# Retention heads: values and gate of a head by seven quarter products instead of eight

**Trace summary.** The page is one execution under the profiler, slowest core; times in us unless marked ns, Lnnn a source line. Parts: engine busy times, 40 slices in busy tenths (PEclk is TensorE's granted clock), DMA queues, the critical chain, the costliest instruction groups (busy, mean ns, idle before and its releaser), DMA issues.

```text
span 1862.6 us, 24027 instructions
## 1 busy us (share of the span) xinstructions
PE 1840.3 (99%) x9444; PEld 1569.4 (84%) x9444; DVE 1133.1 (61%) x1816; ACT 843.1 (45%) x1318; POOL 944.5 (51%) x407
## 2 busy tenths in 40 slices
PE   9999999999999999999999999999999999999998
PEld 7778889898888888888889898998888887888886
DVE  6987775775776333433565445457777766454546
ACT  5345343342354233332454545355666645443544
POOL 5673466475443434333448566574222327674755
PEclk9999999999999999999999999999999999999999
DMA  5222414424232222222243232403333332423221
GB/s 187 91 91 68 153 51 155 151 76 151 68 113 68 91 91 91 68 91 90 83 165 114 68 136 68 136 28 99 101 101 110 103 101 80 136 78 126 91 91 57
DMA packets 142764, 187.10 MB, mean 100 GB/s; under 512 B 4000, under 2 KB 102576, under 8 KB 142528
## 3 DMA queue, kind: packets, MB, share of 16 engines
q1 hardware_dynamic: 135392, 172.76, 28.1%
q10 hardware_dynamic: 7264, 12.86, 2.4%
HBM read 179.28 MB, written 6.33 MB: 100 GB/s over the span
## 4 chain that ended last, share of the span: by engine, by line
PE 80%; DVE 9%; ACT 3%; issue 1%; POOL 1%; DMA 0%; ACTq 0%; DVEq 0%
PE ps L688 26%; PE ps L690 26%; PE ps L689 26%; DVE ps L2066 1%; POOL w_lo L667 1%; ACT w_hi L1198 1%; DVE work L2408 1%; DVE diagonals L1734 1%; DVE xl L1760 0%; DVE probs_t_lo L2427 0%; PE ps L1077 0%; DVE work L2421 0%; PE ps L1011 0%; DVE work L2004 0%; DVE q_hi L2398 0%
## 5 line engine op out<-in xcount | busy, mean ns | idle before, releaser
L667 POOL TENSOR_TENSOR w_lo<-raw,w_hi 128x1024 fp32r<-128x1024 f32 x244 | 591.1, 2431 | 754.9 <-ACT w_hi L1198 754.9
L688 PE MATMUL ps<-xh,w_hi 128*128 128x512 f32 x1408 | 554.0, 393 | 4.9 <-DVE xl L1760 2.7
L690 PE MATMUL ps<-xh,w_lo 128*128 128x512 f32 x1408 | 548.2, 389 | 0.0
L689 PE MATMUL ps<-xl,w_hi 128*128 128x512 f32 x1408 | 548.2, 389 | 0.0
L1198 ACT ACTIVATE w_hi<-raw 128x1024 fp32r<-128x1024 f32 x262 | 273.2, 1057 | 427.9 <-PE ps L690 397.6
L688 PEld LDWEIGHTS ps<-xh,w_hi 128*128 128x128 f32 x1408 | 264.4, 188 | 64.4 <-issue 8.0
L689 PEld LDWEIGHTS ps<-xl,w_hi 128*128 128x128 f32 x1408 | 264.4, 188 | 55.3 <-issue 1.9
L690 PEld LDWEIGHTS ps<-xh,w_lo 128*128 128x128 f32 x1408 | 264.3, 188 | 55.3
L688 PE MATMUL ps<-hid_hi,w_hi 128*128 128x256 f32 (+1 forms) x688 | 228.3, 332 | 1.8 <-DVE hid_lo L2010 0.7
L690 PE MATMUL ps<-hid_hi,w_lo 128*128 128x256 f32 (+1 forms) x688 | 227.1, 330 | 0.0
L689 PE MATMUL ps<-hid_lo,w_hi 128*128 128x256 f32 (+1 forms) x688 | 227.0, 330 | 0.0
(11 more groups left out here) (272 smaller groups left out, 3095.8 us busy)
## 6 DMA issues: line engine op xcount, KB each, us to landing
raw<-in_mlp_w_dram SPq DMA_DIRECT2D x40, 1024.0 KB, 5.4
raw<-in_ret_w_in_dram SPq DMA_DIRECT2D x24, 1024.0 KB, 5.2
work<-in_mlp_w_dram SPq DMA_DIRECT2D x16, 1024.0 KB, 5.7
raw<-in_att_w_in_dram SPq DMA_DIRECT2D x12, 1024.0 KB, 5.5
raw<-in_w_gate_dram SPq DMA_DIRECT2D x11, 1024.0 KB, 5.3
raw<-in_w_up_dram SPq DMA_DIRECT2D x11, 1024.0 KB, 5.5
raw<-in_w_in_dram SPq DMA_DIRECT2D x9, 1024.0 KB, 5.1
raw<-in_ret_w_out_dram SPq DMA_DIRECT2D x8, 1024.0 KB, 5.1
```

The costliest lines, as they stand in the source:

```text
L667: nc.gpsimd.tensor_tensor(half_of(wl[:, b % 2, :], b, half), half_of(source, b, half), half_of(wh[:, b % 2, :], b, half).bitcast(F32), ALU ...
L688: nc.tensor.matmul(o, a[0], b[0], start=first, stop=False, skip_group_check=True)
L689: nc.tensor.matmul(o, a[0], b[1], start=False, stop=False, skip_group_check=True)
L690: return nc.tensor.matmul(o, a[1], b[0], start=False, stop=last, skip_group_check=True)
```

**Starting point.**

| | before |
|---|---|
| time, median of 3 | 1864.39 us |
| span of the profiled execution | 1862.6 us |
| PE busy (matmuls) | 1840.3 us, 99% |
| DVE (VectorE) busy | 1133.1 us, 61% |
| ACT (ScalarE) busy | 843.1 us, 45% |
| POOL (GpSimd) busy | 944.5 us, 51% |
| DMA, mean | 100 GB/s |
| granted PE clock | full in all 40 slices |
| chain that ended last | PE 80%, DVE 9%, ACT 3% |

**Reference program.**

```python
def _retention(h, w_in, gn_g, w_out):
    proj = h @ w_in                                  # 512 x 1024 @ 1024 x 6144
    q, k, v, g = jnp.split(proj, [1024, 2048, 4096], axis=-1)   # 4 heads: q, k of 256, v, g of 512
    q, k = _rope(q, pos), _rope(k, pos) * (RET_DK ** -0.5)
    ...                                              # decayed scores, o = scores @ v, head by head
    o = (o - mu) * lax.rsqrt(var + EPS) * gn_g       # over the 512 columns of a head
    y = jax.nn.silu(g) * o
    return y @ w_out                                 # 512 x 2048 @ 2048 x 1024
```

**Change tried.** Per head, values and gate (two column blocks of 512) are one product of 512 positions by 1024 by 1024, done Strassen-like in seven quarter products of 256 positions by 512 by 512: `h11, d1, h22, d2, d3, h21, d4`. Four of them (`d1, h22, d2, d3`) use sums of quarters of x (made once on VectorE, split in high and low, stored to HBM and fetched into three slots as needed), four use differences of weight quarters (d1, d3 on GpSimd, d2, d4 on VectorE, which also makes the low part of d2 and d4). VectorE adds up the products. The gate now lies positions on partitions, is applied before the transposes, and the group norm's gain after them. q and k of the next head move between d4 and the output blocks. The hardware loop is unrolled.

```diff
+HEAD_QUARTERS = ("h11", "d1", "h22", "d2", "d3", "h21", "d4")
+BY_VECTOR = ("t2", "t4", "d2", "d4")
...
 # gpsimd
+                if kind == "h11":
+                    for cut in (slice(0, 1024), slice(1024, 2048)):
+                        nc.gpsimd.tensor_tensor(first[:, cut], second[:, cut], first[:, cut], ALU.subtract).then_inc(d1_made, 1)
+                if kind == "h22":
+                    for cut in (slice(0, 1024), slice(1024, 2048)):
+                        nc.gpsimd.tensor_tensor(second[:, cut], fourth[:, cut], second[:, cut], ALU.subtract).then_inc(d3_made, 1)
...
 # tensor
-                        for n in range(3):
-                            unit_value(n)
...
+                    def head_quarter(kind, h):
+                        n0 = 2 * head_block("h11", h)
+                        w = weights(c.unit.n // 2 % 2, 512)
+                        for half in range(2):
+                            taken = {"h11": n0 - (1 if h else 2), "d1": n0, "h22": n0 + 3 + half, "d3": n0 + 7 + half, "d4": n0 + 9 + half}
+                            if kind in taken:
+                                pe.wait_ge(unit_taken, taken[kind])
...
+                            for k in range(4):
...
+                                mm = product(ps[:, bank, :], head_operand(kind, k, slice(P * half, P * (half + 1))), [t[:, k, :] for t in w],
+                                             kind in ("h11", "d1", "h21") and k == 0, kind in ("h22", "h21", "d4") and k == 3)
...
+                    first_units(order, double=True)
+                    spread()
+                    for h in range(RET_HEADS):
+                        more = h < RET_HEADS - 1
+                        head_quarter("h11", h)
+                        head_scores()
+                        for kind in ("d1", "h22", "d2", "d3"):
+                            head_quarter(kind, h)
+                        pe.wait_ge(pt_ready, c.next(pt_ready, 4))
+                        head_mix(h, (0, 1))
+                        if not more:
+                            head_mix(h, (2, 3))
+                        head_quarter("h21", h)
+                        if more:
+                            head_mix(h, (2, 3))
+                        head_quarter("d4", h)
+                        if more:
+                            unit8(X, fresh=1, bank=0)
+                            unit8(X, fresh=1, bank=1)
+                        head_turn()
+                        if more:
+                            unit8(X, fresh=2, bank=2)
+                            unit8(X, fresh=3, bank=3)
+                        unit4(H, 4, ready=hid_ready, fresh=2 if more else 0)
+                        for _ in range(3):
+                            unit4(H, 4)
...
 # vector
+                    def head(h, prepare=None):
+                        more = h < RET_HEADS - 1
+                        keep_product(0, sg[:, 0, :])
+                        keep_product(1, sg[:, 1, :])
+                        second_difference(h)
+                        score(h, 0)
+                        score(h, 1)
+                        score_lo(0)
+                        keep_product(2, sg[:, 2, :])
+                        keep_product(3, sg[:, 3, :])
+                        difference_lo("d2", h)
+                        score_lo(1)
+                        score(h, 2)
+                        score(h, 3)
+                        score_lo(2)
+                        score_lo(3)
+                        fourth_difference(h)
+                        if h == 0:
+                            scale_x(range(0, 4))
+                        dve.wait_ge(pt_ready, c.now(pt_ready))
+                        keep_product(2, third_added[0])
+                        keep_product(3, third_added[1])
+                        dve.wait_ge(*c.own())
+                        value_sum(0)
+                        value_sum(1)
...
+                    position_sum(0)
+                    position_sum(1)
+                    position_sum_lo(0)
+                    position_sum_lo(1)
+                    rope(qh, ql, 0)
+                    V.tensor_copy(ms, r1c).then_inc(to_curve, c.made(to_curve))
+                    refine_root()
+                    diagonals(rc2, spread=False)
+                    position_sum(2)
+                    position_sum(3)
+                    position_sum_lo(2)
+                    position_sum_lo(3)
+                    rope(kh, kl, 2, take_r1=True)
```

More of the change, by code:

```diff
@@ L96, with begins_of @@
 LAST_TILES = [4, 6, 5, 7, 0, 2, 1, 3]
+def begins_of(phases, f):
+    return sum(len(BLOCK_KINDS[g]) for g in phases[:phases.index(f)])
 def taps_after(u):
@@ L109, in __init__ @@
     def __init__(self):
-        self.n, self.turn, self.per = 0, None, 0
+        self.n = 0
     def value(self, off=0):
-        return self.n + off if self.turn is None else self.turn * self.per + (self.n + off)
+        return self.n + off
     def beyond(self, k):
-        return self.turn is not None or self.n > k
+        return self.n > k
 class Counts:
@@ L370, in build @@
         mix_ready = sem("mix_ready")
+        holder_landed = [sem(f"holder_landed{i}") for i in range(4)]
+        decay_landed = sem("decay_landed")
+        d1_made = sem("d1_made")
+        d2_made = sem("d2_made")
+        d3_made = sem("d3_made")
+        d4_made = sem("d4_made")
+        d_lo = sem("d_lo")
+        scaled_x = sem("scaled_x")
+        sum_made = sem("sum_made")
+        sum_hi = sem("sum_hi")
+        sum_lo = sem("sum_lo")
+        sums_stored = sem("sums_stored")
+        sum_landed = [sem(f"sum_landed{i}") for i in range(3)]
+        v_hi = sem("v_hi")
+        v_made = sem("v_made")
+        gate_made = sem("gate_made")
         turned_before_att = 4 * RET_HEADS if "ret" in phases else 0
@@ L403, in half_in_psum, with head_block, holder_of, landed @@
             return psum_half(half)
+        raws_before_ret = len([b for b in raw_blocks if b < begins_of(phases, "ret")])
+        def head_block(kind, h):
+            first = begins_of(phases, "ret")
+            if kind in HEAD_QUARTERS:
+                return first + 2 + 11 * h + HEAD_QUARTERS.index(kind)
+            if kind in ("q", "k"):
+                return first + "qk".index(kind) + (11 * (h - 1) + 9 if h else 0)
+            return first + 2 + 11 * h + (9 if h < RET_HEADS - 1 else 7) + ("o0", "o1").index(kind)
+        own_first = raws_before_ret % 2
+        roles = [(2, 3, own_first, 1 - own_first)]
+        for _ in range(1, RET_HEADS):
+            a, b, d, e = roles[-1]
+            roles.append((d, b, e, a))
+        def holder_of(name, h):
+            if name in ("q", "k"):
+                return (own_first, 1 - own_first)["qk".index(name)] if h == 0 else roles[h - 1][2 if name == "q" else 1]
+            if name == "o0":
+                return roles[h][3 if h < RET_HEADS - 1 else 1]
+            return roles[h][{"b11": 0, "b12": 1, "b22": 2, "b21": 3, "o1": 0}[name]]
+        head_loads = [(name, 0) for name in ("q", "k", "b11", "b12")]
+        for h in range(RET_HEADS):
+            head_loads += [("b22", h), ("b21", h)]
+            head_loads += [("q", h + 1), ("k", h + 1)] if h < RET_HEADS - 1 else []
+            head_loads += [("o0", h), ("o1", h)]
+            head_loads += [("b11", h + 1), ("b12", h + 1)] if h < RET_HEADS - 1 else []
+        def landed(name, h):
+            slot = holder_of(name, h)
+            loads = [load for load in head_loads if holder_of(*load) == slot]
+            return holder_landed[slot], 16 * (loads.index((name, h)) + 1)
+        own_at = {head_block(name, h): (name, h) for name in ("q", "k", "o0", "o1") for h in range(RET_HEADS)} if "ret" in phases else {}
+        def head_of(b):
+            return (b - begins_of(phases, "ret") - 2) // 11
+        def head_source(b):
+            if plan[b] == "own":
+                return holders[holder_of(*own_at[b])]
+            return holders[roles[head_of(b)][{"h11": 0, "d1": 0, "h22": 2, "d2": 0, "d3": 1, "h21": 3, "d4": 0}[plan[b]]]]
         def first_turn(f):
@@ L426, in load @@
                 slot = c.block.n % 2
[L428 to L430 removed]
+                if c.block.n > 1:
                     sp.wait_ge(w_lo, lows[2 * raw_blocks[c.block.n - 2] + 2])
@@ L509, in _ @@
                 if f == "ret":
[L510 to L518, removed]
+                    w_tiles, o_tiles = (m.rearrange("(k p) f -> p k f", p=P) for m in (ret_w_in, ret_w_out))
@@ L751, in unit_v @@
                                      k == 0, k == KT - 1)
[L752 to L766, removed]
                 mm.then_inc(unit_done, c.made(unit_done))
@@ L972, in _, with head_operand @@
                 if f == "ret":
-                    def head(h, first=False):
-                        if first:
-                            first_units(order, double=True)
-                        else:
-                            for n in range(4):
-                                unit8(X, fresh=(1, 2, 2, 3)[n])
```

(188 more changed lines are left out.)

379 lines of the change are left out of this document (224 added, 155 removed).

**Forecast.** TensorE was taken to bound retention (busy 100 of 100 us a head). 21.8 us off, 17 on from the ends, 12 on from engines taking turns, given as plus 8 us: 1872 us, range 1851 to 1890.

**Outcome.** New time over old: 1.0209, so slower.

The changed kernel takes 1903.11 us (median of 4 runs, 1902.59 to 1905.02) against 1864.36 us for the kernel before: a ratio of 1.0209, 95% interval 1.0195 to 1.0224, so 38.75 us slower. The span of its profiled execution is 1901.5 us.

A forecast was written before the change was run, and what follows sets the result against it.

The forecast's parts named there:

- The matmuls saved: Retention heads on TensorE: seven quarter products instead of eight remove 96 matmuls of 0.227 us, 21.8 us off.
- Middle heads: Steady heads between first and last: VectorE and GpSimd hindering each other stall TensorE an estimated 5 us a head.
- The first head: Start of the retention stage: 5 us at each of two waits, some 3 us for scalings, a little more from hindrance.
- the spread of the roots: First head, product bringing reciprocal roots to all partitions: waits for VectorE behind q's rotation and new sums, 5 us.
- the scores: First head, scores behind k's rotation: TensorE waits for VectorE, delayed by position sums and low parts, 5 us.
- the scalings of x: First head, four scalings of x on VectorE ahead of the value sums: some 3 us more.
- the taking of turns: VectorE's two-SBUF operations wait for GpSimd's 2.4 us ones in turn: 0 to 20 us on, 12 taken.
- the ends of the stage: First and last retention heads, where TensorE waits for VectorE: 17 us on in the forecast's sum.
- The last head: End of the stage: nothing stands between the last gate product and the transposes and output, 4 us.
- The sum: Whole kernel: 21.8 us off, 17 on from the ends, 12 on from engines hindering each other, given as plus 8 us.
- The way to the other side: Engines hinder each other little, VectorE keeps ahead, only the ends cost some 12 us: 1855 us; faster by over 0.2%: 0.33.

**Why the prediction was right in direction and wrong in size.**

The main cause of the outcome: VectorE's operations that read only SBUF wait, most of them, for the GpSimd operation in progress (2.4 us each), and the change put many more of them, on both engines, in front of waits of TensorE. With GpSimd's work in the retention heads cut to one column in sixteen and nothing else altered, the kernel took 1867.8 us instead of 1903.1; that is 35.3 of the 38.75 us. Below, "GpSimd narrow" means that run.

- **The matmuls saved: right.** The prediction took 96 matmuls of 0.227 us off, 21.8 us. The count fell by exactly 96, from 9444 to 9348.
- **Middle heads: right.** It estimated 5 us of stall a head from the two engines taking turns, about what is saved (5.4 us), and put 12 us for all heads into the sum. Measured: 4.2 us of waits, and the period from transposes to transposes went from 99.42 to 99.29 us. With GpSimd narrow these waits are gone and the period is 94.15 us.
- **The first head: the step that failed.** The prediction said 5 us before the spread of the roots, 5 before the scores and 3 for the scalings of x, 13 us, and only "a little more" for the taking of turns. Measured were 13.0, 4.7, 9.2 and, before the transposes, 1.9 us, 28.8 in all. It had priced the ends of the stage with VectorE's undisturbed durations and kept the taking of turns for the steady part. The two steps of q's turn at 0.69 us each took 2.64 and 2.82 us there, and four scalings of x took 8.96 us beside GpSimd and 2.49 us without it. The rows that it had read already held such a delay at this very place: the diagonals at 558.80 us took 2.93 us in the kernel before, beside a GpSimd operation that its rows leave out, and 0.69 us in the changed kernel at 569.57, with GpSimd idle.

```profile
558.78 5.18 POOL L667 TENSOR_TENSOR w_lo<-raw,w_hi 128x1024 fp32r<-128x1024 f32 x2 [9.31 <-ACT w_hi L1198]
```

- **The first head without the hindrance: right in sum by luck.** With GpSimd narrow the first three waits were 8.0, 3.3 and 0.8 us, 12.1 together, near the forecast's 13, but not in its parts of 5, 5 and 3. It laid the first two on the four position sums. With those cut to one column in sixteen as well, and the scalings of x moved behind the next turn of k, 5.3 and 0.8 us stayed, so the sums were worth some 2.7 and 2.5 us. What it left out is the cover: before, a product of the gate (557.06 to 562.50 us) stood ahead of the spread and hid VectorE's chain, and now nothing does. That this explains the 5.3 us is read from the order of products and was not tested. In the changed kernel as it is, narrow sums brought 1.6 us (1901.5 us), as VectorE then met GpSimd in other places.
- **The last head: too small, for the same reason.** 4 us forecast for the missing cover behind the last gate product, 7.4 us measured before the transposes, and 4.2 us with GpSimd narrow: the price without the hindrance was right. With the waits at its products and before its last mixing the last head has 10.8 us.
- **The clock: left out.** A long wait of TensorE is followed by work at half clock, 8.2 us in the stage. The trace of the kernel before does not show it: its clock is full in all 40 slices, and its longest wait is 1.4 us.
- **The sum.** The forecast had 29 us of stalls (17 at the ends, 12 from the taking of turns) where the trace has 48.0 of waits and 8.2 of clock, hence plus 8 instead of plus 38.75 us, and the time lay above the range. (Its terms, 17 and 12 less 21.8, add up to plus 7.2, not 8.) Some 5 us come from smaller parts that it did not have: attention waits 1.2 us longer, and matmuls start slightly further apart around the waits and in some of the products.
- **The way to the other side.** It was put at 1855 us if the engines hardly hinder each other. The run that comes nearest to that took 1867.8 us: even then 17.4 us of waits and 7.1 us of half clock stay, more than the 12 us that were set for the ends (17 in its own sum). So this design would not have gained anything without the hindrance either (ratio to the kernel before 1.0017); with the position sums cut to one column in sixteen and the scalings of x moved as well it took 1862.3 us, 1.9 us ahead of the kernel before.

The Trainium skill, "GPSIMD Engine Reference", section 1 (Specifications), says that GpSimd's SBUF interfaces are shared with VectorE and that there is contention with VectorE instructions that have two SBUF inputs or run in a 2-port mode. The traces agree for two SBUF inputs: such operations are the ones delayed above. TENSOR_SCALAR operations and copies from SBUF to SBUF are delayed too (a four-column copy took 2.19 us instead of 0.17); in which mode they ran, no row shows. Operations that read PSUM are not delayed (0.64 to 0.69 us for 512 columns), nor are the batch-norm statistics with their one SBUF input: one at 830.99 us takes 0.69 us in the middle of a GpSimd operation, and all 16 of the changed kernel lie between 0.685 and 0.696 us.

**What to carry to other kernels.**

Before VectorE gets work on SBUF operands beside a busy GpSimd, price each such operation at its own time plus up to nearly one whole GpSimd operation, 2.2 us here, and do so at the start and end of a stage as well as in its middle; operations with an input in PSUM were free of it in these traces. Where TensorE is 99% busy, a saving in matmuls is worth only what the helpers' chains leave, so follow the VectorE chain in order to each wait before counting it, and ask which product used to cover that wait and whether it still stands there. A wait is dearer than its length, as work behind it may run at half clock, and removing one wait can bring half clock elsewhere: with the scalings of x moved away a 9.2 us wait went and only 1.5 us came off.

**What the runs showed of the hardware that was not expected.**

- The delay does not depend on the size of VectorE's operation. Four columns waited 2.0 us in a copy (2.19 instead of 0.17 us), 512 columns up to 2.2 us (2.87 instead of 0.68), 1024 columns up to 2.2 us (3.43 instead of 1.22). The GpSimd operations beside them took 2.4 us undisturbed. GpSimd lost less: pairs of its operations took 5.4 to 6.2 us instead of 4.7 to 4.8.
- The clock fell to half also behind waits of only 1.9 us, and not reliably. Before the transposes of the first head it did so in the changed kernel with the scalings of x moved behind the turn of k (transposes 3.28 us) and in the one with narrow position sums (3.52 us), and not in the changed kernel itself (1.94 us), although all three wait 1.9 us there. Why these differ was not settled.
